# A blockwise weight sum in a Strassen-like matmul: made by GpSimd on chip, or by adding transfers

**Profiler page.** The page is one execution under the profiler, slowest core; times in us unless marked ns, Lnnn a source line. Parts: engine busy times, 40 slices in busy tenths (PEclk is TensorE's granted clock), DMA queues, the critical chain, the costliest instruction groups (busy, mean ns, idle before and its releaser), DMA issues.

```text
span 995.9 us, 18177 instructions
## 1 busy us (share of the span) xinstructions
PE 978.2 (98%) x7524; PEld 958.7 (96%) x7524; DVE 661.3 (66%) x958; ACT 468.2 (47%) x780; POOL 113.9 (11%) x116
## 2 busy tenths in 40 slices
PE   8999999999999999999999999999999999999995
PEld 7999999999999999999898999999999999999995
DVE  4898633577776468736666688998634577774457
ACT  4575421255455234546666456764512345553331
POOL 1100000100100000107243001010000000000003
PEclk9999999999999999999999999999999999999998
DMA  9655356445435244362021556263452444435402
GB/s 252 144 129 157 127 102 154 112 107 117 106 96 191 88 125 86 101 196 78 12 85 56 145 151 187 43 170 96 140 146 64 107 106 108 126 125 184 139 20 91
DMA packets 142914, 118.81 MB, mean 119 GB/s; under 512 B 13850, under 2 KB 140542, under 8 KB 142816
## 3 DMA queue, kind: packets, MB, share of 16 engines
q1 hardware_dynamic: 130712, 105.46, 35.6%
q0 software_dynamic: 10880, 10.49, 7.6%
q10 hardware_dynamic: 1240, 1.70, 1.3%
HBM read 113.69 MB, written 4.95 MB: 119 GB/s over the span
## 4 chain that ended last, share of the span: by engine, by line
PE 90%; DVE 5%; ACT 2%; issue 1%; DMA 0%; SPq 0%; DVEq 0%; ACTq 0%
PE banks L1109 39%; PE banks L1123 26%; PE banks L914 19%; PE banks L1299 2%; DVE w_lo L1913 1%; PE banks L1345 1%; PE banks L1343 1%; DVE t_raw L1958 1%; DVE more_lo L1913 0%; DMA x_rows<-in_x_prompt 0%; PE banks L968 0%; PE banks L1317 0%; ACT more_hi L1438 0%; PE banks L1319 0%; PE banks L946 0%
## 5 line engine op out<-in xcount | busy, mean ns | idle before, releaser
L1123 PE MATMUL banks<-h_hi,w_hi 128*128 128x280 f32 (+3 forms) x480 | 139.3, 290 | 0.0
L1123 PE MATMUL banks<-h_hi,w_lo 128*128 128x280 f32 (+3 forms) x480 | 139.0, 290 | 0.0
L1123 PE MATMUL banks<-h_lo,w_hi 128*128 128x280 f32 (+3 forms) x480 | 138.8, 289 | 0.0
L914 PE MATMUL banks<-x_hi,w_hi 128*128 128x280 f32 (+2 forms) x416 | 125.5, 302 | 2.8 <-DVE w_lo L2316 1.5
L914 PE MATMUL banks<-x_lo,w_hi 128*128 128x280 f32 (+2 forms) x416 | 120.1, 289 | 0.0
L914 PE MATMUL banks<-x_hi,w_lo 128*128 128x280 f32 (+2 forms) x416 | 120.0, 288 | 0.0
L1109 PE MATMUL banks<-x_hi,w_hi 128*128 128x280 f32 (+1 forms) x400 | 116.1, 290 | 0.6 <-DVE x_res L2100 0.4
L1109 PE MATMUL banks<-x_hi,w_lo 128*128 128x280 f32 (+1 forms) x400 | 115.8, 290 | 0.0
L1109 PE MATMUL banks<-x_lo,w_hi 128*128 128x280 f32 (+1 forms) x400 | 115.6, 289 | 0.0
L1885 DVE TENSOR_TENSOR w_lo<-w_raw,w_hi 128x1024 fp32r<-128x1024 f32 (+1 forms) x64 | 76.4, 1196 | 56.6 <-ACT w_hi L1422 56.0
L1109 PE MATMUL banks<-t_hi,w_hi 128*128 128x280 f32 x336 | 98.4, 293 | 0.3 <-ACT silu_g L1518 0.3
(11 more groups left out here) (240 smaller groups left out, 2661.6 us busy)
## 6 DMA issues: line engine op xcount, KB each, us to landing
w_raw<-in_ffn_w_down SPq DMA_DIRECT2D x30, 512.0 KB, 3.9
more_raw<-in_ffn_w_down SPq DMA_DIRECT2D x28, 512.0 KB, 3.9
w_raw<-in_ffn_w_gate SPq DMA_DIRECT2D x23, 512.0 KB, 4.0
w_raw<-in_ffn_w_up SPq DMA_DIRECT2D x23, 512.0 KB, 4.9
more_raw<-in_ffn_w_up SPq DMA_DIRECT2D x20, 512.0 KB, 5.5
more_raw<-in_ffn_w_gate SPq DMA_DIRECT2D x20, 512.0 KB, 4.2
w_raw<-in_w_in SPq DMA_DIRECT2D x14, 512.0 KB, 4.7
more_raw<-in_ffn_w_up POOLq DMA_DIRECT2D x20, 256.0 KB, 4.6
```

The lines of the kernel that those rows point to most:

```text
L914: mm = nc.tensor.matmul(out[:, 0:n], w[:, t, :], x(k), start=(k == ends[0] and w is hi and x is rhs_hi), stop=(k == ends[1] and w is lo))
L1123: mm = nc.tensor.matmul(out, w[:, k - k0, c * P:(c + 1) * P], h[:, k, at], start=(k == 0 and w is hi and h is h_hi), stop=(ku == KU - 1 an ...
```

**Starting point.**

| what | value |
|---|---|
| time, median of 3 runs | 997.81 us (997.72 to 998.04) |
| the profiled execution's own time, its span | 997.71 us, 995.9 us |
| granted TensorE clock, mean | 0.996 |
| TensorE (PE) busy | 978.2 us, 98% |
| VectorE (DVE) busy | 661.3 us, 66% |
| ScalarE (ACT) busy | 468.2 us, 47% |
| GpSimd (POOL) busy | 113.9 us, 11% |
| DMA moved | 118.81 MB, of it 10.49 MB by the queue of the adding transfers |

**Computes.**

```python
def swiglu(x, wg, wu, wd):
    return (jax.nn.silu(x @ wg) * (x @ wu)) @ wd

def trunk_layer(x, attend, conv_prev, w_in_l, conv_w_l, w_out_l, wg_l, wu_l, wd_l, g_l, b_l):
    x = layer_norm(DN_ALPHA * x + 0.5 * swiglu(x, wg_l[0], wu_l[0], wd_l[0]), g_l[0], b_l[0])
    y, ks, vs, cs = token_mixer(x, attend, conv_prev, w_in_l, conv_w_l, w_out_l)
    x = layer_norm(DN_ALPHA * x + y, g_l[1], b_l[1])
    x = layer_norm(DN_ALPHA * x + 0.5 * swiglu(x, wg_l[1], wu_l[1], wd_l[1]), g_l[2], b_l[2])
    return x, ks, vs, cs
```

**Modification.** Pool no longer issues the two adding transfers of a pair. It waits for "21" and for "22" and adds them with one tensor operation of 128x1024 elements into the buffer of "21". One semaphore counts the sums, in place of two that alternate. For the very first pair the order of the loads is "21", "22", "11", "12" in place of "21", "11", "12", "22".

```diff
@@ SyncE, loads of a pair
-                for b in ("21", "11", "12", "22") if f + j == 0 else ("11", "12", "21", "22"):
+                for b in ("21", "22", "11", "12") if f + j == 0 else ("11", "12", "21", "22"):
@@ ScalarE, block_hi
                 elif s == 3:
-                    act.wait_ge(s1_summed[j % 2], 32 * ((N_PAIRS * f + j) // 2 + 1))
+                    act.wait_ge(s1_summed, N_PAIRS * f + j + 1)
@@ VectorE, block_sum
                 if i == 2:
-                    dve.wait_ge(s1_summed[j % 2], 32 * (q // 2 + 1))
+                    dve.wait_ge(s1_summed, q + 1)
@@ Pool, second_row_sum
-                key = (pair_unit(f, j), "21")
+                key, other = (pair_unit(f, j), "21"), (pair_unit(f, j), "22")
                 pool.wait_ge(weights_in[RAW[key]], ARRIVED[key])
-                w = w_up[0, f].rearrange("(k p) n -> p k n", p=P)
-                for k in range(0, QT, 2):
-                    nc.gpsimd.dma_start(raw(key, QT)[:, k:k + 2, :], w[:, QT + k:QT + k + 2, (2 + 2 * j) * P:(4 + 2 * j) * P],
-                                        accum_op=ALU.add).then_inc(s1_summed[j % 2], 16)
+                pool.wait_ge(weights_in[RAW[other]], ARRIVED[other])
+                nc.gpsimd.tensor_tensor(raw(key, QT)[:, :, :], raw(key, QT)[:, :, :], raw(other, QT)[:, :, :], ALU.add
+                                        ).then_inc(s1_summed, 1)
```

More of the change, by code:

```diff
@@ L463, in build @@
         blocks_summed = sem("blocks_summed")
-        s1_summed = [sem(f"s1_summed{i}") for i in range(2)]
+        s1_summed = sem("s1_summed")
         p1_copied = sem("p1_copied")
```

**Forecast.** TensorE was taken to bound the kernel; at most 0.8 us of VectorE's wait returned, mostly hidden, against 0.1 us lost per overlap, mostly off the path: net -0.3 us, giving 997.5 us, range 996.2 to 998.9 us.

**Outcome.** Slower: a run takes 2.9% more time than it did.

The changed kernel takes 1027.61 us (median of 4 runs, 1023.92 to 1031.07) against 997.92 us for the kernel before (997.72 to 998.26): a ratio of 1.0294, 95% interval 1.0279 to 1.0308. It is 3% slower, and its executions differ by 7 us where those of the kernel before differ by half a microsecond (by 1.7 us over 13 later ones). The profiled execution is the 1023.92 us one; its span is 1022.1 us, 26.2 us longer than the 995.9 us before.

What follows compares the result with a forecast made beforehand.

Steps and rivals of the forecast that it cites:

- the sum on Pool by itself: Pool's one 1024-column operation per pair, estimated at 2.6 to 4.3 us, with the sum ready earlier than before.
- the 10.5 MB: The 40 adding transfers of 256 KB taken off the DMA queues, 10.5 of 118.8 MB.
- VectorE's one wait of 0.8 us: VectorE's single wait for a transfer's landing: at most 0.8 us comes back, most of it hidden behind TensorE.
- 0.1 us lost per overlap: VectorE operations beside Pool's, sharing the on-chip memory, each lose 0.1 us, off the path nearly everywhere.
- the strongest other way: Pool holds VectorE about 3 us in four sums; half of 12 us reaches TensorE: about 1004 us; slower given 0.12.
- while TensorE's lead is small: Two sums in each feed-forward part, around 25 to 45 us and 650 to 675 us, where holding VectorE could hurt.

**Why the prediction was wrong.**

The prediction was 997.5 us (996.2 to 998.9), no change, with a chance of 0.12 for slower. The changed kernel took 1027.61 us, 3% slower.

**The main cause, shown by runs from both sides.** While Pool adds two blocks of the on-chip memory, VectorE can't run an operation with two inputs there; it stands still until Pool's instruction ends. In the changed kernel 1024-column VectorE operations took up to 3.4 us in place of 1.22, VectorE's busy time rose from 661.3 to 690.2 us at the same number of instructions (18 operations beside Pool's sums hold all of it), and behind the held operations stand the ones that TensorE waits for. With Pool's sum cut to 64 of its 1024 columns and all else as changed, the kernel took 998.37 us beside 998.34 us for the kernel before. With the old transfers in place and a Pool operation of the same size beside them, it took 1043.19 us. No engine is seen to wait for Pool's operation itself, so it isn't its result that comes late.

**Nearly right: the sum on Pool by itself.** Forecast were 2.6 to 4.3 us for one Pool sum; it takes 2.38 us alone, a little less than that, and up to 3.5 us where VectorE is in its way. That the transfers, the 10.5 MB and VectorE's one wait of 0.8 us are worth next to nothing was right too: the kernel in which Pool adds only 64 columns has them all taken away and is not faster.

**Wrong, the step that failed: "0.1 us lost per overlap".** It was read from a 640-column VectorE subtraction that took 0.90 us beside a Pool operation, where 0.82 us was usual, and the two engines were taken to share the memory with a little friction. The row that stood beside it said otherwise. Pool's two 384-column operations took 1.6 us each, though one of 512 columns took 1.3 us, and at the 2.38 us per 1024 columns now measured 384 columns are 0.9 us. Pool had been held for about 0.7 us each time: VectorE had started first and had kept the memory. The 0.90 us itself fits the tail of a hold, and not a mild friction: VectorE's subtraction began at 18.17 us, Pool's first operation ran until about 18.4 us, and an earlier one of the same size that began ahead of Pool's took 0.82 us beside it. The damage was looked for on the engine that had won. In the changed kernel Pool often starts first, and VectorE pays in full: 1.4 us on the average of the 20 sums (28.9 / 20), 2.1 to 2.2 us at nine of them. Cutting each Pool sum into four pieces shows the turn-taking: no 1024-column VectorE operation took over 1.79 us, the four pieces of Pool took 6.8 us together in such a pair, and the kernel took 1015.52 us.

The Trainium skill, page "SBUF — State Buffer", section "SBUF: two separate sides", states this: VectorE and GpSimd share one pair of ports under an exclusive lock, taken for a whole instruction by whichever starts first, and VectorE needs it for an operation with two SBUF inputs when GpSimd's operation reads SBUF. The changed kernel's trace agrees in each point that it can show: a VectorE sum that started 0.12 us after Pool's ended 1.08 us after it, while one with an input in PSUM took its usual 0.70 us beside Pool. Who started first fits the recorded starts there; with a Pool operation right behind a transfer's issue it didn't always (VectorE's had begun 0.58 us ahead by the record and was held).

**Wrong: how many sums would hurt.** The hold of VectorE for Pool's full length was named as the strongest other way, but for four sums only, "while TensorE's lead is small", and half of it reaching TensorE: 1004 us. The lead was read from TensorE's rate, 7.75 matmuls per us with hardly an idle gap. A rate without gaps shows that nothing was late, not how much later it could have been. In the middle of the first feed-forward, one of the places counted as safe, a VectorE delay of 2.13 us left TensorE idle for 1.59 us, so the slack was about half a microsecond. The stretches of the twelve sums in the middle and late parts of the two feed-forwards (six in each) cost 6.4 and 6.1 us; those of the eight at their beginnings 6.7, 5.1 and 1.1 us. The four sums that fell into a down projection, where VectorE had little to do, did no harm: they held it for 1.0 us at most, and TensorE's delay against the kernel before stayed at 7.5 us over the one projection and at 20.1 us over the other.

**Not forecast: why they meet so often.** Pool's sum starts when block "22" has landed, and SyncE starts a pair's loads when VectorE has freed the buffer (between 195 and 300 us it waited nine times for VectorE's splits, 91.2 us in all), so the two engines are likely to be in step. In five pairs Pool's start lay within 1.0 us of VectorE's first block sum: 232.54 and 232.66 us, 256.44 and 256.10, 280.49 and 279.53, 835.05 and 834.55, 857.88 and 857.67; in a sixth it lay within 0.12 us of the second (882.18 and 882.06).

**A smaller share: the clock.** Of the 26.2 us of span, TensorE was idle for 19.5 us more and busy for 6.7 us more, with the same 7524 matmuls. The granted clock stood at 0.5 (1.2 GHz) in three stretches where the kernel before had 1.00: for 3.4 us from 7.5 us on, ahead of any Pool sum, for 3.4 us from 96.3 us, and for 6.8 us from 635.6 us. The last two began while TensorE stood idle, 2.3 us into a wait of 2.6 us and 2.2 us into one of 4.6 us, and each wait goes back to held VectorE operations (the later one to a pair of them that two Pool sums, back to back, kept busy for 6.7 us together). Matched matmul by matmul with the kernel before, TensorE fell behind by another 1.2 us in the stretch at 96.3 us and by 1.8 us in the one at 635.6 us, of which 1.0 us was made up again by 645 us. So the clock is mostly a consequence of the holds, worth some 2 to 3 of the 26 us, and no rival to them. In the four-piece kernel, with shorter waits, the mean clock was 0.995, against 0.990 in the changed kernel's profiled execution and 0.996 before. Why the changed kernel's executions differ by 7 us is not shown: spans of 1022.1, 1024.6, 1027.0 and 1029.3 us came with mean clocks of 0.990, 0.991, 0.987 and 0.986.

**Left open.** Putting off one of those two back-to-back sums shortened the stall at its place (125 in place of 105 matmuls in 20 us), but the kernel took 1025.72 us, not separable from 1027.61 us: VectorE was held as long elsewhere (690.8 us busy). Why the Pool operation beside the old transfers cost VectorE 2.2 us each and not 1.4 wasn't tested; in the trace it is longer (2.84 to 2.91 us in 19 of 20 pairs), and right behind a transfer's issue it also held VectorE operations that by the record had begun before it.

**What to carry to other kernels.**

Before moving an elementwise operation from a DMA queue to Pool, count its full length as time that VectorE may not have, wherever VectorE's operations read two on-chip inputs; Pool's low busy share (11% here) says nothing about that. When two engines overlap in a trace, check the durations of both against the same operation alone: the one that is unhurt may be the one that holds the other. If Pool must do it, short pieces bound each hold (12 of 30 us came back here), and the sums that cost nothing here were those in stretches where VectorE had little to do.

**What the runs showed of the hardware.**

- Pool's 128x1024 float32 addition takes 2.38 us alone; VectorE's takes 1.22 us. An addition of two on-chip blocks on Pool that takes 2.38 us can therefore cost VectorE more time (up to 2.2 us of standing still) than the 1.22 us for which VectorE would do it itself.
- The hold works both ways, and it ends with the instruction: Pool's sum took 3.15 us (256.44 us) where VectorE's had begun 0.34 us ahead of it, and four 256-column pieces took 6.84 us between VectorE operations of up to 1.76 us.
- VectorE operations with an input in PSUM passed beside Pool's at their usual length (0.70 to 0.74 us for 528 or 560 columns).
- The granted clock fell to half (1.2 GHz) for 6.8 us, beginning 2.2 us into a TensorE wait of 4.6 us, and for 3.4 us, beginning 2.3 us into a wait of 2.6 us.
- 40 adding transfers of 256 KB, issued by Pool, cost nothing measurable: 998.34 us with them, 998.37 us with a Pool sum of 64 columns in their place.
